# Six expert slots in place of five, shared down products ahead of the experts, a smaller item table

**Trace summary.** The page is one execution under the profiler, slowest core; times in us unless marked ns, Lnnn a source line. Parts: engine busy times, 40 slices in busy tenths (PEclk is TensorE's granted clock), DMA queues, the critical chain, the costliest instruction groups (busy, mean ns, idle before and its releaser), DMA issues.

```text
span 1101.1 us, 19316 instructions
## 1 busy us (share of the span) xinstructions
PE 1040.9 (95%) x6471; PEld 609.5 (55%) x6472; DVE 397.4 (36%) x951; ACT 279.4 (25%) x733; POOL 297.8 (27%) x502
## 2 busy tenths in 40 slices
PE   3999999999998999899999989989999999999894
PEld 1677755556666446665555545555555555555541
DVE  3633310665755127642222222222222222222157
ACT  3200003665754005022112111111111112111132
POOL 1000002003431000334444433424344343434312
PEclk9999999999999999999999999999999999999998
DMA  8822245005760006659989999999999999999982
GB/s 331 301 77 77 77 172 183 4 1 218 288 225 1 0 1 264 244 206 412 379 318 406 413 415 415 415 415 411 402 367 369 407 413 413 415 414 414 358 319 96
DMA packets 80516, 304.31 MB, mean 276 GB/s; under 512 B 13478, under 2 KB 15592, under 8 KB 63064
## 3 DMA queue, kind: packets, MB, share of 16 engines
q1 hardware_dynamic: 63480, 268.26, 62.2%
q0 software_dynamic: 16336, 33.08, 8.0%
q10 hardware_dynamic: 656, 2.36, 0.5%
HBM read 290.52 MB, written 33.82 MB: 295 GB/s over the span
## 4 chain that ended last, share of the span: by engine, by line
PE 54%; DMA 7%; DVE 2%; SPq 1%; POOL 1%; ACT 1%; issue 1%; ACTq 0%; POOLq 0%; DVEq 0%
PE bank L1135 26%; PE bank L1142 12%; DMA arena<-in_w_down 7%; PE bank L1057 5%; PE bank L1128 4%; PE bank L1192 1%; PE bank L743 1%; PE bank L744 1%; PE bank L1223 1%; POOL arena L592 1%; PE bank L1147 1%; SPq L400 1%; PE bank L1063 1%; DVE arena L2004 0%; DVE arena L2024 0%
## 5 line engine op out<-in xcount | busy, mean ns | idle before, releaser
L1135 PE MATMUL bank<-arena 128*64 128x256 f32 x2880 | 334.0, 385 | 11.7 <-DMA arena<-in_w_down 11.7
L1135 PEld LDWEIGHTS bank<-arena 128*64 128x64 f32 x2880 | 203.4, 138 | 117.0 <-issue 27.1
L1993 DVE COPY arena<-bank 128x512 f32<-128x512 f32 x90 | 62.3, 692 | 346.8 <-PE bank L1135 346.8
L1142 PE MATMUL bank<-arena 128*64 128x512 f32 x728 | 171.9, 592 | 0.6 <-DVE arena L1986 0.6
L607 POOL DMA_INDIRECT arena<-h_rows,arena x94 | 99.3, 1056 | 85.9 <-POOL arena L604 81.4
L615 POOL DMA_INDIRECT y_rows<-arena x91 | 93.2, 1024 | 83.4 <-POOL arena L612 39.8
L792 PE MATMUL bank<-arena 128*128 128x288 f32 x448 | 108.9, 406 | 0.3 <-DVE arena L1639 0.3
L792 PEld LDWEIGHTS bank<-arena 128*128 128x128 f32 x448 | 85.0, 190 | 24.5 <-issue 1.1
L1501 ACT ACTIVATE arena<-bank 128x128 f32<-128x128 f32 x90 | 25.0, 278 | 269.7 <-PE bank L1135 269.7
L1986 DVE COPY arena<-bank 128x512 f32<-128x512 f32 x91 | 62.9, 692 | 78.2 <-PE bank L1142 78.2
L1142 PEld LDWEIGHTS bank<-arena 128*64 128x64 f32 x728 | 53.0, 137 | 65.0 <-issue 51.6
(11 more groups left out here) (297 smaller groups left out, 1074.1 us busy)
## 6 DMA issues: line engine op xcount, KB each, us to landing
arena<-in_w_gate SPq DMA_DIRECT2D x64, 1024.0 KB, 13.5
arena<-in_w_up SPq DMA_DIRECT2D x64, 1024.0 KB, 16.3
arena<-in_w_down SPq DMA_DIRECT2D x64, 1024.0 KB, 18.0
arena<-in_w_ada SPq DMA_DIRECT2D x8, 2048.0 KB, 11.9
arena<-in_w_in SPq DMA_DIRECT2D x5, 2048.0 KB, 7.9
arena<-in_w_ada SPq DMA_DIRECT2D x8, 1024.0 KB, 17.6
arena<-y_rows SPq DMA_DIRECT2D x4, 2048.0 KB, 18.2
arena<-in_w_out SPq DMA_DIRECT2D x2, 2048.0 KB, 9.7
```

The lines of the kernel that those rows point to most:

```text
L1135: last = pe.matmul(bank[0][n * SLOT:n * SLOT + SLOT, 0:2 * P].rearrange("p (g f) -> p g f", f=P), HGT[:, k % 4, k // 4, :], w[:, :, n * P: ...
L1142: last = pe.matmul(bank[3][n * SLOT:n * SLOT + SLOT, :], AE[:, f, :], DN[j][:, f, 512 * n:512 * n + 512], start=(f == 0), stop=(f == 1))
L1993: dve.tensor_copy(hgt, bank[1][:, :]).then_inc(hgt_ready, 1)
```

**Starting point.**

| what | value |
|---|---|
| median of three executions | 1103.39 us (1099.98 to 1104.03) |
| profiled execution, its own time | 1102.85 us |
| its span in the profile | 1101.1 us |
| TensorE busy | 1040.9 us (95%) |
| VectorE, ScalarE, GpSimd busy | 397.4, 279.4, 297.8 us |
| gate and up matmuls (L1135) | 2880 instructions, 334.0 us, idle before them 11.7 us, ended by the load of `in_w_down` |
| down matmuls (L1142) | 728 instructions, 171.9 us |
| HBM read, written | 290.52 MB, 33.82 MB |
| first gate and up matmul | 484.60 us |
| DMA rate in the stretch of the experts | 316 to 416 GB/s |

**Task.**

```python
def moe_ffn(h, p):
    scores = jax.nn.sigmoid((h @ p['w_router']).astype(jnp.float32))
    ...                                   # 6 experts a row, weights wts, as a matrix comb (rows x 64)
    g = jnp.einsum('td,edf->tef', h, p['w_gate'])      # 64 x 1024 x 256
    u = jnp.einsum('td,edf->tef', h, p['w_up'])        # 64 x 1024 x 256
    a = jax.nn.silu(g) * u * comb[..., None].astype(h.dtype)
    routed = jnp.einsum('tef,efd->td', a, p['w_down']) # 64 x 256 x 1024
    shared = (jax.nn.silu(h @ p['w_sg']) * (h @ p['w_su'])) @ p['w_sd']
    return routed + shared

x = x + g2[:, None] * moe_ffn(h2)         # g2: the second gate, one row per sequence
y = rms(x) * g_final
```

**Change tried.**

- Six slots for the experts' weights (`NS = 6`). The new slot's gate and up weights lie where the routing's scratch was, its down weights beside them. The loops go over six experts.
- The shared down products of all five tiles stand after the routing and ahead of the first expert. VectorE multiplies each by the gate and adds it to X at once, so the rows of the second gate (`on_rows(40, ...)`) stand there too. The load of the shared down weights stands after the item table; the loads of the new slot and of the fifth expert's down weights wait until the last tile is added.
- The item table has 64 rows in place of 128 (each product is made once, not twice); VectorE copies it to both halves. One-hot matrices have three buffers in place of two, GpSimd writes nine of the thirty item matrices in place of twelve, and tiles 2 to 4 of the table stand inside the third pass of the shared input products.

```diff
-        NS = 5
-        DN = [at(a_att + 4096 + 2048 * i, 2, D) for i in (3, 0, 1, 2)] + [at(a_tmp + 5120, 2, D)]
-        gu_base = [a_ring + 4096 * r_late[0], a_att, a_ring + 4096 * r_late[1], a_ring + 4096 * r_free, a_h]
+        NS = 6
+        DN = [at(a_att + 4096 + 2048 * i, 2, D) for i in (3, 0, 1, 2)] + [at(a_att + 4096 + 6 * 2048, 2, D), at(a_tmp + 5120, 2, D)]
+        gu_base = [a_ring + 4096 * r_late[0], a_att, a_ring + 4096 * r_late[1], a_ring + 4096 * r_free, a_h, a_att + 4096 + 4 * 2048]
...
@@ sync engine
             sp.wait_ge(start_ready, 1)
-            load_down(4, 4)
-            sp.wait_ge(exp_ld[4], 16)
+            load_down(5, 5)
+            sp.wait_ge(oh_done, NT * TOPK)
+            sp.dma_start(WSD, w_sd[0].rearrange("(f p) n -> p f n", p=P)).then_inc(sh_ld, 16)
+            sp.wait_ge(exp_ld[5], 16)
             sp.wait_ge(sg_done, 4)
             load_wide(3, 3)
             load_wide(4, 4)
-            sp.dma_start(WSD, w_sd[0].rearrange("(f p) n -> p f n", p=P)).then_inc(sh_ld, 16)
+            sp.wait_ge(sx_added, LAM_BASE + NT)
+            load_down(4, 4)
+            load_wide(5, 5)
...
@@ GpSimd
-            for t in (0, 2):
-                if t:
-                    pool.wait_ge(oh_done, TOPK * (t - 1))
-                for k in range(TOPK):
-                    pool.tensor_scalar(OHI[0][:, k, :], ITEMS, COLF[:, t, k:k + 1], None, ALU.is_equal).then_inc(ohi_ready, 1)
-
+            for k in range(OH_SPLIT):
+                pool.tensor_scalar(OHI[0][:, k, :], ITEMS, COLF[:, 0, k:k + 1], None, ALU.is_equal).then_inc(ohi_ready, 1)
             pool.wait_ge(h2_stored, 16 * NT)
+            for k in range(TOPK):
+                pool.tensor_scalar(OHI[2][:, k, :], ITEMS, COLF[:, 2, k:k + 1], None, ALU.is_equal).then_inc(ohi_ready, 1)
...
@@ TensorE
-                for half in range(2):
-                    last = pe.matmul(bank[7][half * SLOT:half * SLOT + SLOT, 0:IC], OHP[t % 2][:, k, :], OHI[t % 2][:, k, :], ...)
-                last.then_inc(oh_done, 1)
...
+                    pe.matmul(bank[7][0:SLOT, 0:IC], OHP[t % 3][:, k, :], OHI[t % 3][:, k, :], ...).then_inc(oh_done, 1)
+            one_hots(0)
+            one_hots(1)
             pe.wait_ge(sc_ready, 1)
-            shared_in(2)
+            def rest_of_table(k):
+                if k == 2:
+                    for t in (2, 3, 4):
+                        one_hots(t)
+            wide(WSG, HT, 2, *SGB[2], chunk=rest_of_table).then_inc(sg_done, 1)
...
             turn_in()
+            on_rows(40, 0, 0, 2).then_inc(g2_mm, 1)
             pe.wait_ge(wtq_ready, LAM_BASE + 1)
-            pe.wait_ge(exp_ld[4], 16)
+            pe.wait_ge(hgt_ready, 1)
+            on_rows(40, 1, 1, 3).then_inc(g2_mm, 1)
+            pe.wait_ge(as_ready, 1)
+            pe.wait_ge(sh_ld, 48)
+            for t in range(NT):
+                if t >= 2:
+                    pe.wait_ge(sx_read, t - 1)
+                r = ROWS[t]
+                for f, n in ((0, 0), (1, 0), (0, 1), (1, 1)) if t < 4 else ((0, 0), (0, 1), (1, 0), (1, 1)):
+                    last = pe.matmul(sx_out(t, n), SA[:, f, t * P:t * P + r], WSD[:, f, 512 * n:512 * n + 512], start=(f == 0), stop=(f == 1))
+                last.then_inc(sx_done, 1)
+            pe.wait_ge(g2_ready, 2)
+            pe.wait_ge(exp_ld[5], 16)
...
-            with pe.Fori(0, HALF_TURNS) as g:
-                experts(g * NS, NS, g)
-            pe.wait_ge(as_ready, 1)
-            pe.wait_ge(sh_ld, 48)
-            shared_out(0)
-            shared_out(1)
-            with pe.Fori(HALF_TURNS, NE // NS) as g:
+            with pe.Fori(0, NE // NS) as g:
                 experts(g * NS, NS, g)
...
-            for t in (2, 3):
-                pe.wait_ge(g2_ready, t - 1)
-                shared_out(t)
+            rank_out(0, 2)
+            rank_out(1, 2)
+            pe.wait_ge(hgt_ready, items + 1)
+            pe.wait_ge(yo_ready, items + 2)
             rank_out(3, 3)
-            for t in range(4):
-                rank_out(t, 2)
+            rank_out(2, 2)
+            rank_out(3, 2)
...
             pe.wait_ge(acc_ready, 1)
-            shared_out(4)
...
@@ VectorE
-                chain(dve.tensor_tensor(OHP[t % 2], PLACES..., PLF..., ALU.is_equal))
-                dve.tensor_tensor(OHP[t % 2], OHP[t % 2], RECF..., ALU.mult).then_inc(ohp_ready, 1)
+                for k in range(TOPK):
+                    ins = dve.tensor_scalar(OHP[t % 3][:, k, :], PLACES, PLF[:, t, k:k + 1], RECF[:, t, k:k + 1], ALU.is_equal, ALU.mult)
+                ins.then_inc(ohp_ready, 1)
...
+            for t in range(NT):
+                r = ROWS[t]
+                dve.wait_ge(sx_done, t + 1)
+                dve.wait_ge(g2_ready, 1 + t // 4)
+                for x in range(2):
+                    c = slice(512 * x, 512 * x + 512)
+                    ins = dve.tensor_tensor(SX[t % 2][0:r, c], sx_out(t, x), G2[t // 4][0:r, c], ALU.mult)
+                ins.then_inc(sx_read, 1)
+                dve.wait_ge(sx_read, t + 1)
+                dve.tensor_tensor(X[0:r, t, :], X[0:r, t, :], SX[t % 2][0:r, :], ALU.add).then_inc(sx_added, 1)
```

More of the change, by code:

```diff
@@ L44 @@
 NONE = 1 << 14
+OH_SPLIT = 3
 def build(nc, x_prompt, x_sample, cache_a_k, cache_a_v, cache_b_k, cache_b_v, c_prompt, c_sample, w_ada, b_ada,
@@ L226, in build @@
         OHP = [rt(TOPK, SLOT) for _ in range(2)]
+        OHI.append(at(a_tmp + 3072, TOPK, IC))
+        OHP.append(at(a_tmp + 3072 + TOPK * IC, TOPK, SLOT))
+        assert 3072 + TOPK * (IC + SLOT) <= 4224
         WSD = at(oh_base, 2, D)
+        SX = [at(a_att + 4096 + 4 * 2048 + D * i, D) for i in range(2)]
+        assert a_att + 4096 + 4 * 2048 + 2 * D <= oh_base
         EJ = at(a_tmp + 4736, TOPK, NE)
@@ L236, in build @@
         US = at(a_tmp, D)[0:TS]
-        FREED = {5: 4, 4: 0, 3: 1, 2: 2}
+        FREED = {5: 5, 4: 0, 3: 1, 2: 2}
         YW = {k: at(gu_base[j], 4, D) for k, j in FREED.items()}
@@ L282, in build @@
         g2_mm, g2_ready = sem("g2_mm"), sem("g2_ready")
+        sx_done, sx_read, sx_added = sem("sx_done"), sem("sx_read"), lam_bc
         exp_ld = [sem(f"exp_ld{i}") for i in range(NS)]
@@ L351, in build, with sx_out @@
         SDB = [(4, 5), (6, 7), (0, 1), (2, 3), (4, 4)]
-        HALF_TURNS = 4
         def sd_out(t, n):
             return bank[SDB[t][n]][0:P, :] if t < 4 else bank[SDB[t][n]][n * TS:n * TS + TS, :]
+        def sx_out(t, n):
+            return bank[4 + 2 * (t % 2) + n][0:P, :] if t < 4 else bank[4][n * TS:n * TS + TS, :]
         def b_stat(v, h):
@@ L1107, in _, with one_hots @@
             shared_in(1)
[L1108 to L1113, removed]
-                pe.wait_ge(ohp_ready, t + 1)
-                for half in range(2):
-                    last = pe.matmul(bank[7][half * SLOT:half * SLOT + SLOT, 0:IC], OHP[t % 2][:, k, :], OHI[t % 2][:, k, :], start=(u == 0), stop=(u == NT * TOPK - 1))
-                last.then_inc(oh_done, 1)
-            pe.wait_ge(sc_ready, 1)
-            shared_in(2)
+            def one_hots(t):
+                pe.wait_ge(ohp_ready, t + 1)
+                for k in range(TOPK):
+                    if t == 0 and k < OH_SPLIT:
+                        pe.wait_ge(ohi_ready, k + 1)
+                    elif t == 2:
+                        pe.wait_ge(ohi_ready, OH_SPLIT + k + 1)
+                    elif k == (OH_SPLIT if t == 0 else 0):
+                        pe.wait_ge(ohi_rest, {0: 1, 1: 2, 3: 3, 4: 4}[t])
+                    pe.matmul(bank[7][0:SLOT, 0:IC], OHP[t % 3][:, k, :], OHI[t % 3][:, k, :], start=(t == 0 and k == 0), stop=(t == NT - 1 and k == TOPK - 1)).then_inc(oh_done, 1)
+            one_hots(0)
+            one_hots(1)
+            pe.wait_ge(sc_ready, 1)
+            def rest_of_table(k):
[3 more added lines that the diff above has]
+            wide(WSG, HT, 2, *SGB[2], chunk=rest_of_table).then_inc(sg_done, 1)
             pe.wait_ge(idx_ready, 1)
@@ L1208, in _ @@
             down(3)
[L1210 to L1213, removed]
             def rank_out(t, k):
@@ L1222, in rank_out @@
                 for n in range(2):
-                    last = pe.matmul(sd_out(t, n), diag(t, k), y_row(t, k)[:, 512 * n:512 * n + 512], start=False, stop=(k == ON_PE[t][-1]))
+                    last = pe.matmul(sd_out(t, n), diag(t, k), y_row(t, k)[:, 512 * n:512 * n + 512], start=(k == ON_PE[t][0]), stop=(k == ON_PE[t][-1]))
                 if k == ON_PE[t][-1]:
                     last.then_inc(sd_done, 1)
-            for t in (2, 3):
-                pe.wait_ge(g2_ready, t - 1)
-                shared_out(t)
+            rank_out(0, 2)
+            rank_out(1, 2)
+            pe.wait_ge(hgt_ready, items + 1)
+            pe.wait_ge(yo_ready, items + 2)
             rank_out(3, 3)
-            for t in range(4):
-                rank_out(t, 2)
+            rank_out(2, 2)
+            rank_out(3, 2)
             for t in range(4):
@@ L1240, in _ @@
                 for n in range(2):
```

(26 more changed lines are left out.)

**Predicted.** TensorE was taken to bound the experts (90 items, 542 us), loads close behind at about 415 GB/s. Experts ending about 5 us earlier, 2.6 us in the tail and some 2 us of stall, summed as 9.5 us, gave 1094 us, range 1086 to 1102.

**Outcome.** About level: a run takes 0.41% more time than it did.

| | before | after |
|---|---|---|
| median | 1102.46 us (7 runs) | 1106.34 us (7 runs, 1104.98 to 1109.54) |
| ratio | | 1.0041, 95% interval 1.0028 to 1.0054 |
| span of the profiled execution | 1101.1 us | 1104.4 us |
| first gate and up matmul | 484.5 us | 496.4 us |
| last item's gate and up matmuls begin | 1042.7 us | 1044.9 us |

A forecast was written before the change was run, and what follows sets the result against it.

The forecast's parts named there:

- The first expert 12.5 us later, at about 497 us: Start of the experts: moved shared down products and gate rows delay it 12.5 us, after the shorter table's 5 us back.
- From there TensorE saves 7.1 us in the middle: Middle of the experts' stretch: 7.1 us of shared down products leave it for ahead of the first expert.
- I expect 10 of the 15 us of waits and slow clock to go: Experts' stretch: sixth slot lets loads use full-slot time, as near 570 us; 10 us go, experts end about 5 us earlier.
- The 10 us in which DMA stands idle ahead of the first expert: Before the last shared tile is added: some 10 us of idle DMA, counted against the sixth slot's gain.
- The strongest way to a slower time: Experts' loads start late, stay saturated; all waits stay, experts end 5.4 us later, about 1107 us; slower by over 0.5%: 0.08.
- The tail: After the experts: TensorE loses some 10 us of work, rank-0 rows' addition ends at 1068.1 us; first sum gains 2.6 us.
- The further 2 us, if the last stall went wholly: End of the kernel, where VectorE paces: some 2 us more may come if the last stall goes wholly.
- The smaller item table was to give back 5 us: Ahead of the first expert: the table's matmuls wait less and fill the third pass, about 5 us back.
- The terms as written, 4.6, 2.6 and 2 us: Whole kernel: experts ending about 5 us earlier, tail gain 2.6 us, last stall some 2 us; sum given as 9.5 us.

**Why the prediction was wrong.**

The prediction gave 1094 us, range 1086 to 1102, and 0.76 for faster by over 0.5%. Measured: 1106.34 us, slower by 0.4% and clear of noise (1.0028 to 1.0054). The direction was wrong; the result lies in the band within 0.5%, which had 0.16.

The main cause: TensorE begins the experts 12 us later, because 15.9 us of shared down products stand ahead of them, and the middle gives back only 7.1 us of that. Through full slots the delay is also passed to the weight loads, which were to make up the rest. They then run at 409 to 415 GB/s until 1000 us, land 2 to 5 us after their old times from 590 us on, and leave TensorE 8.1 us of waits. With the shared products left out and the loads held 3 us longer than in the change, the kernel took 1101.9 us, and with nothing held either 1095.96 us; with TensorE kept late and only the loads let go early it took 1107.03 us, no gain at all. The sixth slot works against the delay: with five slots and all else kept the time is 1116.07 us.

The spans add up: 11.9 us at the first expert, less 7.1 us in the middle, less 2.8 us of waits and slow clock, plus 1.1 us in the tail make 3.1 us, against 3.3 us measured.

Point by point:

- "The first expert 12.5 us later, at about 497 us" was right: 11.9 us, 496.4 us.
- "From there TensorE saves 7.1 us in the middle": the work did leave the middle. But at the last item TensorE stood 2.2 us later, where the forecast had it 5 us earlier, and the next step is why.
- "I expect 10 of the 15 us of waits and slow clock to go" is the step that failed. The waits for weights fell from 11.7 to 8.1 us, and the slow items after them cost more, (6.19 - 3.60) + (5.36 - 3.60) = 4.35 us in place of 2 x (5.36 - 3.60) = 3.5 us. So 2.8 us went, not 10. The account nearly closes: 11.9 - 7.1 - 3.6 + 0.8 = 2.0 us against 2.2 measured. The forecast counted the sixth slot from the loads' old place, as if TensorE's start did not move that place. By 590 us DMA was 1.7 MB, about 4 us, behind, and the sixth slot's 2 MB between 760 and 1000 us did not win it back: the down weights that ended the last wait landed 2.2 us later than before. The slot's worth by itself was not small, 9.7 us: it was spent.
- The 10 us in which DMA stands idle ahead of the first expert, which the prediction named as what stands against the gain, was the wrong suspect. It costs nothing when TensorE is late, since loads let go early fill the slots and wait; with TensorE early, a hold 3 us longer costs 5.9 us.
- "The strongest way to a slower time", the sixth slot not getting ahead and the waits staying, at about 1107 us, is near what happened and had 0.08 with any other way to over 0.5% slower. Its reason was half right: the loads did stay saturated and behind, but not for having started late. Nor did all waits stay.
- The tail: the prediction had 2.6 us gained, since only the rank-0 rows, the last that VectorE adds ahead of the first sum, would hold it up. That was wrong; the tail lost 1.1 us. The rank-0 rows landed about as forecast after the last item (their addition began at 1067.68 us). But TensorE, with 7.1 us of products gone, stood still for 7.8 us for the rank-2 rows, and its next 24 records took 12.95 us in place of 10.31. With 16 spare matmul records put into that wait the first sum came 2.4 us sooner; the time was 1105.07 us, within the noise of the change's. The removed products had been filling a wait and keeping the clock up. The further 2 us, if the last stall went wholly, did not come: that stall stayed at 3.9 us.
- The smaller item table was to give back 5 us. In the profile of the change the last shared input pass ended 4.2 us sooner than before. With the smaller table alone it ended 2.3 us sooner, and the kernel took 1099.0 us against 1102.37 us, so that gain does reach the end.
- The terms as written, 4.6, 2.6 and 2 us, add up to 9.2 us and not to 9.5, which changes nothing here.

At full rate DMA moved 415 GB/s at a DMA share of 1.02 from 590 to 760 us. The Trainium skill's page Perfetto Trace Analysis, section Roofline, says that a core whose neighbour is idle is bounded by its 16 DMA engines, about 435 GB/s together; the trace agrees, with all 16 engines busy a little below that figure. The granted clock in the tail was 0.78 and 0.71 of full in the two 10 us stretches around the wait, and 1.00 in the same stretches with the spare matmuls; 0.78 and 0.71 lie between the two levels of 1.2 and 2.4 GHz. The Trainium skill's page TensorE: Matmul & The Clock Gate, section "Part 1: The HAM clock gate", says that the slow level is the default and activity releases it, and the trace agrees: the clock fell with the idle time and stayed up without it.

What stays open: how the 17 us between the smaller table alone on the kernel before (1099.0 us) and the whole change with five slots (1116.1 us) split between the products' place and the tail's order. Six slots with the shared products at their old place were not tried, so that they would be faster than either kernel is not shown. In the kernels without the shared products TensorE also stood still for 3.3 to 3.4 us ahead of the first expert with no releaser in the profile, which was not followed up.

**What to carry to other kernels.**

Where transfers run at their full rate behind a compute engine, find the last time that the buffers are all full and the DMA engines run short of loads. In this kernel what delayed compute before that time delayed the later transfers too, and not all that compute saved after it reached the end. So move work behind that point, not ahead of it, and price another buffer from the place that the transfers then have. Work that fills a wait is free. Taking it out can cost, through the slower clock after the idle time.

**What the runs showed of the hardware.**

Halving the table's products did not halve TensorE's time for them. One group of 36 records in order of time, first of the kernel before, where pairs of products went to the two halves of the output partitions, then of the kernel after, where all go to one half:

```profile
460.01 2.84 PE L1116 MATMUL bank<-arena 128*64 128x123 f32 x36 [0.24 <-POOL arena L592]
```

```profile
458.99 4.03 PE L1132 MATMUL bank<-arena 128*64 128x123 f32 x36
```

That is 79 against 112 ns a record, so two products to different halves cost less than two to the same half; they seem to overlap. All 120 records would take 9.5 us at 79 ns, the 60 that are left 6.7 us at 112 ns: 2.8 us saved. TensorE's waits for the one-hot matrices, 2.1 us in the kernel before, are gone as well.

After a wait of 3.96 us an item's matmuls took 6.19 us in place of 3.60, with a granted clock of 0.50 from 728 to 734 us, so the wait cost 6.5 us and not 4. Another of 2.85 us, in the kernel before at 644.6 us, left the next item at full speed (3.67 us for its first to last record in order of time, as any other). Yet one of 2.00 us, at 1029.0 us in the same kernel and one item after another of 1.91 us, was followed by an item of 5.36 us. The price of a wait is not proportional to its length.
